# The prefix pass of a hybrid decoder step, rebuilt on bf16 tiles that are transposed without a norm

## What was changed

The prefix tiles are loaded by GpSimd's queue as bf16, cast in the transfer, instead of as f32 by SyncE's, in the order in which they are used, with the four blocks of key weights between them. They are transposed as they come, without a norm. `g_mix` is multiplied into a copy of the key weights and of the gate weights, and into the state products as they are copied out. The reciprocal roots of the tokens' mean squares are taken from ScalarE's sums for four tiles at a time; they are applied to the gate rows (a diagonal matrix times ones on TensorE gives them along the free axis) and, squared, to the decayed keys as these are copied. The bias of the gate moves from a row of the product to the exponential. Products of p1 are made tile by tile, between the transposes, and two state products are half done before p0's keys are there. The main tiles are loaded and normed later: six buffers replace eight, two of them at 18 and 26 KB where prefix tiles lie.

```diff
-XB = (0, 1, 2, 3, 0, 2, 3, 1, 0)
+XB = (0, 1, 2, 3, 0, 1, 4, 5, 0)
...
     m.gmix = at(149.84375, [128, D], F32)
-    m.x = [at(k, [128, D], F32) for k in (157.84375, 165.84375, 120, 128, 88, 96, 104, 112)]
...
     m.ss = [at(173.84375 + i / 32, [128, 2], F32) for i in range(4)]
-    m.xnP = at(0, [128, 8, D], BF16)
...
     m.Wh = [s.rearrange("p (v k n) -> p v k n", v=2, k=16) for s in slot]
...
-    ("al", "p1"): 4, ("la", "p1"): (5, 0, 1, 2), ("k", "p1"): (3, 4, 5, 0),
-    ("al", "p0"): 1, ("la", "p0"): (2, 3, 4, 5), ("k", "p0"): (0, 1, 2, 3),
+    "gm": (0, 1, 2, 3), "S": (4, 5), "U": (4, 5) + 4 * (0, 1, 2, 3),
+    ("al", "p1"): 4, ("rs", "p1"): 5, ("la", "p1"): (5, 4, 5, 4), ("k", "p1"): (0, 1, 2, 3),
+    ("al", "p0"): 5, ("rs", "p0"): 4, ("la", "p0"): (4, 5, 4, 5), ("k", "p0"): (0, 1, 2, 3),
     ("al", "s"): 0, ("la", "s"): (1, 2, 3, 0), ("k", "s"): (4, 5, 1, 2), ("q", "s"): (0, 4, 0, 4), ("v", 8): (3, 5),
...
     def x_tr(kind, t, *halves):
-        xn = m.xnP[:, t, :] if kind == "p" else m.aT[:, t, :, :].rearrange("p k j -> p (k j)")
+        xn = m.xP[:, t, :] if kind == "p" else m.aT[:, t, :, :].rearrange("p k j -> p (k j)")
         for hf in halves:
             b = tr()
             take(b, "xt", kind, t, hf)
             pe.wait_ge(s.dve_init, s.dve_init.at("ident"))
-            pe.wait_ge(s.dve_norm, s.dve_norm.at("xn", kind, t))
+            if kind == "p":
+                pe.wait_ge(s.ld_xp[t], s.ld_xp[t].at())
+            else:
+                pe.wait_ge(s.dve_norm, s.dve_norm.at("xn", kind, t))
             transposes(tb(b), [xn[:, (hf * 8 + j) * 128:(hf * 8 + j + 1) * 128] for j in range(8)]).then_inc(
                 ps.mark("xt", kind, t, hf), 1)
...
+    def prev_tile(bank, i, w, t, slot):
+
+        pe.wait_ge(s.dve_xt, s.dve_xt.at("p", t, 1))
+        return dense(bank[:, i * 128:(i + 1) * 128], w, lambda k: m.apT[:, slot, k, :], 16)
+
+    def alow_prev(g, *ns):
+        for i in ns:
+            bank = take(BANK["al", g], "al", g) if i == 0 else ps.ap[BANK["al", g]]
+            pe.wait_ge(s.pool_init, s.pool_init.at("walow4g"))
+            mm = prev_tile(bank, i, lambda k: m.walow4g[:, k, :], TILES[g][i], PREV_SLOT[g] + i)
+            if i == 3:
+                mm.then_inc(ps.mark("al", g), 1)
+
+    def keys_prev(g, c, *ns):
+        for i in ns:
+            bank = take(BANK["k", g][c], "k", g, c) if i == 0 else ps.ap[BANK["k", g][c]]
+            pe.wait_ge(s.dve_wk, s.dve_wk.at(c))
+            mm = prev_tile(bank, i, lambda k: m.WkP[:, c, k, :], TILES[g][i], PREV_SLOT[g] + i)
+            if i == 3:
+                mm.then_inc(ps.mark("k", g, c), 1)
+
+    def root_rows(g):
+
+        bank = take(BANK["rs", g], "rs", g)
+        for i in range(4):
+            pe.wait_ge(s.dve_dec, s.dve_dec.at("diag", g, i))
+            mm = nc.tensor.matmul(bank[:, i * 128:(i + 1) * 128], lhsT=m.onerow, rhs=m.diag[:, i, :], start=True, stop=True)
+        mm.then_inc(ps.mark("rs", g), 1)
+
+    def decay_prev(g, *cs):
+        pe.wait_ge(s.ld_wa2b, s.ld_wa2b.at())
+        for c in cs:
+            bank = take(BANK["la", g][c], "la", g, c)
+            pe.wait_ge(s.dve_dec, s.dve_dec.at("alow", g))
+            nc.tensor.matmul(bank[:], lhsT=m.wa2b[32 * c:32 * c + 16, :], rhs=m.alow[32 * c:32 * c + 16, :], start=True,
+                             stop=True).then_inc(ps.mark("la", g, c), 1)
...
     def keys(g, *cs):
         for c in cs:
             bank = take(BANK["k", g][c], "k", g, c)
-            pe.wait_ge(s.ld_wk[c], s.ld_wk[c].at())
+            if g == "p0":
+                pe.wait_ge(s.dve_wk, s.dve_wk.at(c))
+            else:
+                pe.wait_ge(s.ld_wk[c], s.ld_wk[c].at())
             normed(g)
-            dense(by_tile(bank, g), lambda k: m.Wc[0][:, c, k, :], lambda k: rows(g, k), 16).then_inc(ps.mark("k", g, c), 1)
+            w = m.WkP if g == "p0" else m.Wc[0]
+            dense(by_tile(bank, g), lambda k: w[:, c, k, :], lambda k: rows(g, k), 16).then_inc(ps.mark("k", g, c), 1)
...
+    def state_u_half(g, *ds):
+        for d in ds:
+            bank = take(BANK["U"][d], "U", d) if g == "p1" else ps.ap[BANK["U"][d]]
+            for pair in range(2):
+                pe.wait_ge(s.act_kd, s.act_kd.at(g, pair))
+            for i, t in enumerate(TILES[g]):
+                mm = nc.tensor.matmul(bank[:], lhsT=m.xP[:, t, d * 128:(d + 1) * 128], rhs=m.kdtok[t // 4][:, t % 4, :],
+                                      start=g == "p1" and i == 0, stop=g == "p0" and i == 3)
+            if g == "p0":
+                mm.then_inc(ps.mark("U", d), 1)
 
     def state_u(*ds):
         for d in ds:
-            bank = take(BANK["U"][d % 4], "U", d)
-            for g in ("p1", "p0"):
-                for pair in range(2):
-                    pe.wait_ge(s.act_kd, s.act_kd.at(g, pair))
-            dense(bank[:], lambda t: m.xnP[:, t, d * 128:(d + 1) * 128], lambda t: m.kdtok[t // 4][:, t % 4, :], 8).then_inc(
-                ps.mark("U", d), 1)
+            state_u_half("p1", d)
+            state_u_half("p0", d)
...
     gain_rows()
-    for t in (4, 5, 6, 7):
-        x_tr("p", t, 0, 1)
-    alow("p1")
+    x_tr("p", 4, 0, 1)
+    alow_prev("p1", 0)
+    keys_prev("p1", 0, 0)
+    x_tr("p", 5, 0, 1)
+    alow_prev("p1", 1)
+    keys_prev("p1", 0, 1)
+    keys_prev("p1", 1, 0, 1)
+    x_tr("p", 6, 0, 1)
+    alow_prev("p1", 2)
+    keys_prev("p1", 0, 2)
+    keys_prev("p1", 1, 2)
+    keys_prev("p1", 2, 0, 1, 2)
+    x_tr("p", 7, 0, 1)
+    alow_prev("p1", 3)
+    keys_prev("p1", 0, 3)
+    keys_prev("p1", 1, 3)
+    root_rows("p1")
+    keys_prev("p1", 2, 3)
+    keys_prev("p1", 3, 0, 1)
+    decay_prev("p1", 0, 1)
     x_tr("p", 0, 0, 1)
-    keys("p1", 0)
+    keys_prev("p1", 3, 2, 3)
+    decay_prev("p1", 2, 3)
     x_tr("p", 1, 0, 1)
-    decay("p1")
-    keys("p1", 1)
+    alow_prev("p0", 0, 1)
     x_tr("p", 2, 0, 1)
-    keys("p1", 2)
+    alow_prev("p0", 2)
     x_tr("p", 3, 0, 1)
-    keys("p1", 3)
-    alow("p0")
+    alow_prev("p0", 3)
+    root_rows("p0")
+    keys("p0", 0)
+    decay_prev("p0", 0, 1)
+    keys("p0", 1)
     kd_tr("p1", 0)
-    decay("p0")
-    keys("p0", 0)
+    decay_prev("p0", 2, 3)
+    keys("p0", 2)
     kd_tr("p1", 1)
-    keys("p0", 1, 2, 3)
+    keys("p0", 3)
+    state_u_half("p1", 0, 1)
     kd_tr("p0", 0)
-    x_tr("m", 8, 0)
     kd_tr("p0", 1)
-    state_u(0, 1, 2, 3, 4, 5, 6, 7)
-    x_tr("m", 8, 1)
-    x_tr("m", 0, 0, 1)
+    state_u_half("p0", 0, 1)
+    state_u(2, 3, 4, 5, 6, 7)
+    x_tr("m", 8, 0, 1)
     state_s(0, 1, 2, 3, 4)
     state_u(8, 9)
     state_s(5, 6)
     state_u(10, 11)
+    x_tr("m", 0, 0, 1)
...
+    def square_prev(n):
+        t = PREV[n]
+        act.wait_ge(s.ld_xp[t], s.ld_xp[t].at())
+        if n >= 2:
+            act.wait_ge(s.act_norm, s.act_norm.at("sq", "p", n - 2))
+        nc.scalar.activation(out=m.sqj[n % 2], in_=m.xP[:, t, :], func=AF.Square, scale=float(D) ** -0.5,
+                             accum_out=m.ssP[:, n:n + 1]).then_inc(s.act_norm.mark("sq", "p", n), 1)
+
+    def roots_prev(g):
+
+        i = 4 * (g == "p0")
+        for n in range(i, i + 4):
+            act.wait_ge(s.act_norm, s.act_norm.at("sq", "p", n))
+        nc.scalar.activation(out=m.lnP[:, i:i + 4], in_=m.ssP[:, i:i + 4], func=AF.Ln, bias=EPS).then_inc(
+            s.act_norm.mark("ln", g), 1)
+        act.wait_ge(s.act_norm, s.act_norm.at("ln", g))
+        nc.scalar.activation(out=m.rsP[:, i:i + 4], in_=m.lnP[:, i:i + 4], func=AF.Exp, scale=-0.5).then_inc(
+            s.act_norm.mark("rs", g), 1)
+        nc.scalar.activation(out=m.rs2P[:, i:i + 4], in_=m.lnP[:, i:i + 4], func=AF.Exp, scale=-1.0).then_inc(
+            s.act_norm.mark("rs2", g), 1)
+
+    def rows_copy(g):
+        src = bank("rs", g)
+        if g == "p0":
+            act.wait_ge(s.dve_dec, s.dve_dec.at("alow", "p1"))
+        nc.scalar.copy(out=m.rsB, in_=src[:]).then_inc(s.act_dec.mark("rsB", g, drains=("rs", g)), 1)
+
...
+    def log_prev(g, c):
+
+        act.wait_ge(s.dve_dec, s.dve_dec.at("nb"))
+        src = bank("la", g, c)
+        nc.scalar.activation(out=m.la[:, c, :], in_=src[:], func=AF.Exp, scale=-1.0, bias=m.nbcol[:, c:c + 1]).then_inc(
+            s.act_dec.mark("e", g, c, drains=("la", g, c)), 1)
+
+    def log1_prev(g, c):
+        act.wait_ge(s.act_dec, s.act_dec.at("e", g, c))
+        nc.scalar.activation(out=m.la[:, c, :], in_=m.la[:, c, :], func=AF.Ln, bias=1.0).then_inc(
+            s.act_dec.mark("la", g, c), 1)
...
     def kd_copy(g, pair):
         src = bank("kdt", g, pair)[:].bitcast(BF16)
-        nc.scalar.copy(out=m.kdtok[0 if g == "p0" else 1][:, :, pair * 256:(pair + 1) * 256],
-                       in_=src.rearrange("p (t j) -> p t j", t=4)).then_inc(s.act_kd.mark(g, pair, drains=("kdt", g, pair)), 1)
+        i = 4 * (g == "p0")
+        act.wait_ge(s.act_norm, s.act_norm.at("rs2", g))
+        for t in range(4):
```

(285 more changed lines are left out.)

40 lines of the change are left out of this document (9 added, 31 removed), and 1 row of the table BANK.

## What the kernel has to compute

```python
def hybrid_layer(h, p_l, s0, g_mix, w_in, w_a2, b_a, ...):
    a = rmsnorm(h, g_mix)                        # h * rsqrt(mean(h*h) + EPS) * g_mix
    z = a @ w_in
    q, k, v, r, alow, u, vg = split_cols(z, IN_SIZES)
    log_a = jax.nn.log_sigmoid((alow @ w_a2 + b_a).astype(jnp.float32)) / GLA_TAU
    o, s_new = gla_recurrence(q, k, v, log_a, s0)   # S_t = diag(exp(log_a_t)) S_{t-1} + k_t^T v_t
    ...                                             # gating, output projection, SwiGLU, embedding
```

## The kernel as it stood

| | us |
|---|---|
| median of 3 runs | 1809.92 (1808.95 to 1810.88) |
| the profiled execution, span of its slowest core | 1812.8 |
| the 8 cores of that execution | 1804.7 to 1812.8 |
| TensorE busy, of 1812.8 | 1771.0 (98%) |
| VectorE busy | 788.2 (43%) |
| ScalarE busy | 505.4 (28%) |
| GpSimd busy | 134.0 (7%) |

### One profiled run, no edit

How to read it: one execution, slowest core, us unless ns; L and a number is a source line. 1 busy time by engine, 2 the same in 40 slices (tenths; PEclk the granted TensorE clock), 3 DMA queues, 4 the chain that set the end, 5 groups by cost and what they waited for, 6 DMA issues and landing times.

```text
span 1812.8 us, 26519 instructions; the slowest of 8 cores (1804.7 to 1812.8 us)
## 1 busy us (share of the span) xinstructions
PE 1771.0 (98%) x9940; PEld 941.1 (52%) x9940; DVE 788.2 (43%) x1215; ACT 505.4 (28%) x935; POOL 134.0 (7%) x139
## 2 busy tenths in 40 slices
PE   5999999999999999999999999999999999999997
PEld 3465545544544556555555555565646564644443
DVE  6555524835533511232424151515151515158886
ACT  5645324744631410000000000000000000007787
POOL 1001221113000000000000000000000000000000
PEclk9999999999999999999999999999999999999999
DMA  9951587175574162424243332424243332456432
GB/s 258 244 130 36 156 204 149 33 152 93 165 172 87 30 117 47 93 47 91 50 78 63 64 77 52 89 47 93 48 79 61 67 74 51 93 116 142 98 87 93
DMA packets 66772, 177.91 MB, mean 98 GB/s; under 512 B 27476, under 2 KB 28884, under 8 KB 62808
## 3 DMA queue, kind: packets, MB, share of 16 engines
q0 software_dynamic: 28960, 108.60, 33.0%
q1 hardware_dynamic: 37400, 67.10, 11.6%
q10 hardware_dynamic: 288, 0.52, 0.1%
HBM read 259.90 MB, written 18.87 MB: 154 GB/s over the span
## 4 chain that ended last, share of the span: by engine, by line
PE 93%; DMA 3%; DVE 1%; issue 1%; ACT 1%; SPq 0%; ACTq 0%; DVEq 0%; POOLq 0%
PE pf L282 89%; DMA arena<-xp 2%; PE pf L287 1%; DMA arena<-st 1%; DMA arena<-w_k 1%; PE pf L390 0%; PE pf L450 0%; PE pf L462 0%; SPq L2427 0%; PE pf L520 0%; DVE arena L1707 0%; PE pf L342 0%; PE pf L483 0%; DVE arena L1914 0%; PE pf L484 0%
## 5 line engine op out<-in xcount | busy, mean ns | idle before, releaser
L282 PE MATMUL pf<-arena 128*128 128x512 bf16 (+2 forms) x8904 | 1696.9, 353 | 6.4 <-ACT arena L958 2.0
L282 PEld LDWEIGHTS pf<-arena 128*128 128x128 bf16 x8904 | 866.5, 98 | 809.0 <-issue 23.1
L1826 DVE TENSOR_TENSOR arena<-pf,arena 128x384 bf16<-128x384 f32 x132 | 73.6, 558 | 606.9 <-PE pf L282 606.9
L1126 ACT ACTIVATE arena<-pf 128x384 bf16<-128x384 f32 x132 | 64.8, 491 | 894.5 <-PE pf L282 894.5
L1836 DVE TENSOR_TENSOR arena<-pf,arena 128x512 f32<-128x512 f32 x396 | 271.5, 691 | 64.5 <-DVE arena L1836 50.5
L2296 POOL DMA_DIRECT2D arena<-w_f x44 | 30.9, 702 | 670.0 <-PE pf L282 641.0
L287 PE MATMUL pf<-arena 128*128 128x128 bf16 x556 | 42.2, 230 | 19.7 <-DVE arena L1484 9.9
L287 PEld LDWEIGHTS pf<-arena 128*128 128x128 bf16 x556 | 36.7, 103 | 28.8 <-issue 23.3
L1484 DVE SCALAR_TENSOR_TENSOR arena<-arena 128x2048 bf16<-128x2048 f32 x17 | 39.8, 2349 | 18.3 <-ACT arena L868 18.2
L1796 DVE TENSOR_TENSOR arena<-pf,arena 128x512 f32<-128x512 f32 x36 | 24.8, 689 | 50.9 <-PE pf L282 50.9
L2339 POOL TENSOR_TENSOR arena<-arena 128x1024 f32<-128x1024 f32 x16 | 30.5, 1905 | 139.0 <-ACT arena L973 139.0
(11 more groups left out here) (169 smaller groups left out, 822.8 us busy)
## 6 DMA issues: line engine op xcount, KB each, us to landing
arena<-w_f POOLq DMA_DIRECT2D x44, 1024.0 KB, 10.7
arena<-w_f POOLq DMA_DIRECT2D x11, 2048.0 KB, 14.0
arena<-xm SPq DMA_DIRECT2D x18, 1024.0 KB, 10.7
arena<-w_tok POOLq DMA_DIRECT2D x8, 2048.0 KB, 23.1
arena<-xp SPq DMA_DIRECT2D x8, 1024.0 KB, 19.2
arena<-st SPq DMA_DIRECT2D x16, 512.0 KB, 5.3
sso<-arena SPq DMA_DIRECT2D x16, 512.0 KB, 2.9
arena<-w_out POOLq DMA_DIRECT2D x4, 2048.0 KB, 20.9
```

Source lines behind the costliest of these rows:

```text
L282: mm = nc.tensor.matmul(o, lhsT=lhs(k), rhs=rhs(k), start=k == 0, stop=k == nk - 1)
L1126: nc.scalar.activation(out=m.sg[q % 2][:, 0:n], in_=src[:, 0:n], func=AF.Silu).then_inc(s.act_sg.mark(u, c, gi, drains=("f1", u, c, gi, 0) ...
L1826: nc.vector.tensor_tensor(out=m.hT[fb % 2][:, j, t0 * 128:t1 * 128], in0=src[:, 0:n], in1=m.sg[q % 2][:, 0:n], op=ALU.mult).then_inc(s.dve ...
```

## Forecast, written ahead of the run

TensorE is nearly full once the main tiles' transposes restart, so that restart sets the end. State products ending earlier (-6 us) plus later loads behind them (+10) gave +4 us: 1813.5 us, range 1803 to 1822.

## On the chip

New time over old: 1.0173, so slower.

The kernel after takes 1841.55 us (median of 4 runs, 1840.93 to 1843.53), 1.0173 times the kernel before (95% interval 1.0150 to 1.0195): 31 us slower. Where four cores of a profiled execution had a lower granted clock than the other four, the text takes the other four. The first fence is the page of the slowest core of the profiled execution: span, busy times, and the rows of the 40 slices (46 us each) that changed.

The account below looks back on a forecast made before the run.

Parts of the forecast that it names:

- slower: Whole kernel: the change makes it slower, chance 0.48, against faster 0.27 and same 0.25.
- -6: First part, before the pause: the last state product ends some 6 us earlier, near 110 instead of 116.8.
- +10: Between last state product and restart of the transposes: about 17 us where it was 7, from late main-tile loads.
- the restart of the transposes moves the end: Main-tile transposes, going on at 123.69 us: TensorE is nearly full from there, so moving that restart moves the end.
- the late loads make a pause: Behind the last state product: tiles 6, 7 and 8 load only then, so transposes restart about 17 us after it.
- the term of the loads: After the last state product: three tiles, 3.1 MB at 250 to 414 GB/s, take 8 to 12 us.
- the first part gets shorter by 6 us: Prefix pass: second decay product at 58 us, state products at 76 to 77, the last ending some 6 us earlier.
- strongest way to the other side: Prefix pass: early bf16 tiles start state products near 66 us; with the same late restart, about 1803 us.

## Looking back

### Why the prediction was wrong

The main cause of the measured 31 us is that main tiles are loaded too late, ahead of copies that TensorE needs in the fixed lists of ScalarE and VectorE. The number of buffers alone does not make it: of the eight before, main tiles used four, which came free early, and on core 3 the last of their nine loads was issued at 89.8 us. After the change they have six, two of them over prefix tiles that are in use until the last state product; the loads of the tiles at places 6, 7 and 8 of the loading order are issued from 126.2 to 127.4 us. ScalarE and VectorE wait for these tiles ahead of two copies that empty PSUM banks, and TensorE waits for the copies: 27.0 us pass from the end of the last state product to the sample tile's decay product (here called the pause and the restart), where the kernel before needs 7.4. With tiles 6 and 7 loaded early alone, the pause fell to 17.5 us and the kernel took 1833.87 us instead of 1841.55; with a free buffer for the third as well, and the norms moved up, it was 11.5 us and 1827.95. Moving the copies ahead of the squares of these tiles would be another way out; no run tried it. The other 12 us come from a first part that ends later, which the prediction had wrong in sign. It held slower for the likeliest outcome, but both terms of its sum, -6 and +10, were off: they came out at +12 and +19.6.

- **That the restart of the transposes moves the end: right.** TensorE is nearly full from there on. In the kernel after the restart came 31.2 us later and the spans of the cores were 31.8 us longer, and in the six runs with changes to it the two agreed within 2 us.
- **That the late loads make a pause: right in kind, too small.** The prediction put the restart of the transposes 17 us after the last state product, 10 later than before; it was 25 us in the profiled core (126.14 to 151.37). What failed is the term of the loads: it counted 8 to 12 us until the last of three tiles was there. The three took 11.3, 14.0 and 15.8 us from issue to landing, so the last was there 17 us after the last product; the square, norm and copies behind it took 8 us more, about as counted. The prediction gave the engines' whole rate to these 3.1 MB, but the query weights and the sample states were under way at the same time: from 126.2 to 151.4 us the engines moved 6.2 MB (14.5 us at 244 GB/s and 10.7 at 253). A load of such a tile takes 4.7 us at least in this trace; in the run with tiles 6 and 7 loaded early, the ninth tile, issued after both at 125.72, still took 11.54 us beside weights and states. The Trainium skill, page "DMA: Bandwidth & Descriptors", section "Issuing engines are not separate DMA queues", says that transfers of all issuing engines run on the same 16 DMA engines and interleave; the trace agrees, with the engines 99% busy from 126.2 to 140.7 us, when SyncE's tiles and states and GpSimd's weights were under way.
- **What was not counted: the lower clock, a small term.** The mean granted clock was 0.50 from 140.7 to 151.4 us in the kernel after, and 0.78 from the restart to the end of the sample's keys. Before the change the same stretch behind the restart had 0.83, so most of it is no cost of the change. The windows of core 3, after and then before (us, busy us and count of each engine, clock, DMA share and GB/s):

```profile
126.20:140.70 14.50, 3.90 (x52) 3.53 (x49) 1.33 (x3) 2.42 (x5) 0.00 (x0) 0.74 0.99 244
140.70:151.40 10.70, 1.04 (x9) 0.83 (x10) 9.45 (x8) 6.98 (x11) 0.00 (x0) 0.50 0.73 253
152.30:162.80 10.50, 10.50 (x105) 8.41 (x105) 3.73 (x10) 3.67 (x9) 0.00 (x0) 0.78 0.01 2
```

```profile
120.80:131.00 10.20, 10.20 (x110) 8.17 (x109) 3.66 (x10) 3.67 (x9) 0.00 (x0) 0.83 0.17 53
```

  A granted clock of 0.50 is the lower level, 1.2 GHz, after TensorE had stood still for most of 20 us. In the chain of waits of the kernel after 16 transposes take 1.82 us at 153.13 and 0.89 us at 105.73, that is 114 and 56 ns each. The Trainium skill, page "TensorE: Matmul & The Clock Gate", section "Wait — 56ns, not 53.3ns?", gives 106.7 and 55.6 ns for 128 columns at the two levels; the trace is near both. The kernel before has 16 transposes of 1.78 us at the same place. From the restart to the end of the sample's keys it needs 10.0 us (120.82 to 130.81) and the kernel after 10.5 (152.32 to 162.84): behind the restart the change costs half a microsecond by it.
- **That the first part gets shorter by 6 us: wrong, it got longer by 12.** This step failed outright. The prediction added up ScalarE's steps for the second half of the prefix and put its decay product at 58 us. It started at 70.66, and ScalarE's own steps were not what held it up, as its timeline in the kernel after shows:

```profile
43.00 0.58 ACT L951 COPY arena<-pf 128x512 f32<-128x512 f32 x1 [11.69 <-PE pf L378]
...
66.32 0.59 ACT L951 COPY arena<-pf 128x512 f32<-128x512 f32 x1 [4.09 <-PE pf L378]
...
71.88 1.27 ACT L1012 ACTIVATE arena<-pf,arena 128x512 f32<-128x512 f32 x2 [4.98 <-PE pf L386]
```

  ScalarE stood idle 11.69, 4.09 and 4.98 us, each time for TensorE, which itself waited 13.1 us for VectorE's copies of transposed tiles in the whole prefix pass, 4.0 of them (1.97, 0.94 and 1.10) for tiles of the second half. From the last gate product of the second half to its decay product the kernel after needs 7.7 us (62.95 to 70.66). The kernel before needed 1.8 (57.24 to 59.05, TensorE's timeline of core 3; the second 16 of the 32 are the gate product):

```profile
50.17 7.07 PE L282 MATMUL pf<-arena 128*128 128x512 bf16 x32 [0.81 <-DMA arena<-w_k]
...
59.05 1.48 PE L342 MATMUL pf<-arena 17*128 17x512 f32 x8 [0.62 <-ACT arena L882]
```

  In the 7.7 us lie a diagonal that stands behind four decayed keys on VectorE, the row product, its copy, the product with the gate rows, and one key product of 4.71 us that stands ahead of the decay in TensorE's list. With the root rows left out, on top of the early loads, the state products ended 2.9 us earlier, which is the measured price of the roots on the median core.
- **What stays open.** Of the 12 us in the first part 7 were left without the root rows. By the timeline the second half's gate products end later (62.95 us, 57.24 before) because each of its four tiles goes through transposes, a copy on VectorE and a product of its own, where the kernel before made them in one go over transposes that it had done beside its key products. That was not isolated. A run that made the first half's gate rows ahead of its key products had its root rows 6 us earlier, but not the state products: it still waited 3.1 us for copies of tiles in the second half. That tiles arrive late does not explain the second half: the last prefix load was issued by 18 us and none took over 27.7 us to land, so all were there by 46 us, before the second half's first transposes.

The prediction's strongest way to the other side, state products from 66 us on, rested on tiles that come early. The bf16 tiles were all there by 46 us, and the state products still began at 91.80.

### What to carry to other kernels

When a buffer is moved to save space, read for each load what must be done before it may start, and put that beside when the data are needed: two tiles over a region that is in use until the end of a stage, and a third behind them, made a pause 20 us longer while the DMA engines had stood idle a few microseconds before. Read as well what stands behind a late tile in each list: here TensorE needed two copies, not the tiles. A chain that crosses several engines, each with a fixed list, is not the sum of one engine's steps; price it by what stands ahead of each step in the list of the engine that does it. And a scale that is applied later is off one engine's list but may put four small steps between two products that used to follow each other.

### What the runs showed of the hardware

A tiny load landed late while the DMA engines were full (90% busy or more from 3.75 us on). In the transfers of the kernel after (KB each, us from issue to landing) the 2 KB of the gate's bias took 12.1 us beside the cast loads of prefix tiles and key weights, and 128 KB issued a microsecond earlier took 2.8:

```profile
arena<-w_al SPq DMA_DIRECT2D x1, 128.0 KB, 2.8
...
arena<-b_ac SPq DMA_DIRECT2D x1, 2.0 KB, 12.1
```

VectorE's first step of the prefix pass, a negation of these four columns, stood ahead of the first tile's copy and held it until 14.92 us. A run that put it behind the copies of three tiles, and reordered the first half besides, made the first gate product at 12.24 us (core 0) instead of 16.46 (core 3), but the state products no earlier.
